# A gated-delta-rule layer on TensorE: the first unit starts without its zero state, DMA issues move from ScalarE to SyncE, the step table is replaced, and the state update becomes two 64-row products

### What is the reference?

```python
# per head; v head h uses q/k head h // 2; CHUNK = 64 tokens at a time
G = cumsum(g); decay = exp(G_i - G_j) for j <= i
m = strict lower(beta * (k k^T) * decay)
u, w = solve(I + m, [v * beta, k * beta * exp(G)])
v_new = u - w @ S
o = (q * exp(G)) @ S + ((q k^T) * decay) @ v_new
S = S * exp(G_last) + (k * exp(G_last - G))^T @ v_new
```

### What was edited?

Six edits. Unit 0 has no seq1: seq2 multiplies `TT` with `bv` itself, seq3's sums are copied to S and `on`, the memset of S goes, and seq1 waits for the sample group's state only at unit 9. The transfers of swap and fetch are issued by SP, swap before sub 2's load of the next turn, fetch behind `lanes_in`. The table of places is new for nearly all steps. `vnd` goes: the state update is two products of 64 rows each, one per head, into F[0] and F[1].

```diff
-LANES_OUT_AT, LANES_IN_AT = 5, 11
+SWAP_AT, LANES_OUT_AT, LANES_IN_AT = 2, 5, 11
...
-                "seq1": [10.01, 33.01, 38.01, 42.01, 45.04, 56.01, 62.02, 67.01, 73.03, 81.02],
...
+                "seq1": [32.06, 39.02, 47.04, 52.01, 56.03, 62.01, 69.01, 77.03, 86.01],
...
+            def swap(turn):
+
+                wait(sp, kkq_took.after(turn, 2, ago=1))
+                wait(sp, os_sum.after(turn, SAMP, ago=1))
+                sp.dma_start(kqk[:, :, 0:2, :], kq[:, :, 1:3, :]).then_inc(swapped.sem, 16)
+                sp.dma_start(kqk[:, :, 2, :], kq[:, :, 0, :]).then_inc(swapped.sem, 16)
+                for h in range(2):
+                    r = slice(C * h, C * h + C)
+                    sp.dma_start(QK[r, :, C - C * h:P - C * h], QKc[r]).then_inc(swapped.sem, 16)
+
+            def fetch(p):
+
+                for src, dst, sig in ((scratch["G"], dec, g_in), (scratch["beta"], bdec, b_in)):
+                    for h in range(2):
+                        sp.dma_start(dst[64 * h:64 * h + 64, :], src[bass.ds(2 * p + h, 1), :].broadcast_to([64, NPAD])
+                                     ).then_inc(sig.sem, 16)
...
                 for n in range(SUBS):
+                    if n == SWAP_AT and turn.behind:
+                        swap(turn)
                     if n == LANES_OUT_AT and turn.behind:
                         lanes_out(turn)
                     if n == LANES_IN_AT:
                         lanes_in(turn)
+                        if turn.split:
+                            fetch(p + 1)
...
                     elif what == "seq1":
                         c, = a
-                        if c == 0 or c == SAMP:
-                            wait(pe, s_zero.after(turn))
+                        if c == SAMP:
                             wait(pe, s_in.after(turn))
-                        if c == 0:
-                            wait(pe, swapped.after(turn, ago=1))
-                        if c > 0:
-                            wait(pe, s_made.after(turn, c - 1))
-                        elif not (turn.fixed and p == 1):
-                            wait(pe, s_made.after(turn, SAMP, ago=1))
+                        wait(pe, s_made.after(turn, c - 1))
...
-                        nc.tensor.matmul(F[1][:, 0:HD], TT[:, c, :], Rr[:, :], start=True, stop=True
+                        nc.tensor.matmul(F[1][:, 0:HD], TT[:, c, :], Rr[:, :] if c else bv[:, 0, :], start=True, stop=True
                                          ).then_inc(vn_sum.sem, 1)
...
                         nc.tensor.matmul(F[0][:, 0:HD], QK[:, c, :], vn[:, :], start=True, stop=True)
-                        nc.tensor.matmul(F[0][:, HD:3 * HD], kc[:, c, :], vnd[:].rearrange("p h v -> p (h v)"),
-                                         start=True, stop=True).then_inc(os_sum.sem, 1)
+                        for h in range(2):
+                            r = slice(C * h, C * h + C)
+                            m = nc.tensor.matmul(F[h][:, HD:2 * HD], kc[r, c, :], vn[r, :], start=True, stop=True)
+                        m.then_inc(os_sum.sem, 1)
...
-                        nc.scalar.activation(vn[:], F[1][:, 0:HD], ACT.Copy)
-                        for h in range(2):
-                            r = slice(64 * h, 64 * h + 64)
-                            m = nc.scalar.activation(vnd[r, h], F[1][r, 0:HD], ACT.Copy)
-                        m.then_inc(vn_made.sem, 1)
+                        nc.scalar.activation(vn[:], F[1][:, 0:HD], ACT.Copy).then_inc(vn_made.sem, 1)
...
+                        if c == 0:
+                            if again:
+                                wait(dve, o_turned.after(turn, 2, ago=1))
+                                wait(dve, s_out.after(turn, ago=1))
+                            for h in range(2):
+                                nc.vector.tensor_copy(S[:, 0, h], F[h][:, HD:2 * HD])
+                            nc.vector.tensor_copy(on[:, 0], F[0][:, 0:HD]).then_inc(s_made.sem, 1)
+                            continue
```

More of the change, by code:

```diff
@@ L194 @@
 PAIR_PLACES = {
[L195 to L217, removed]
[5 rows of a table removed]
[L223 to L227, removed]
@@ new lines @@
+                "split": [1.02, 2.01, 3.01, 21.01, 22.01, 32.02, 46.01, 55.02, 61.01, 67.02, 73.01, 80.01, 89.03,
+        95.02],
+                "evac": [3.03, 32.04, 49.03, 67.01],
+                "tap": [4.01, 18.01, 19.01, 21.02, 32.05, 35.01, 35.02, 36.01, 56.01, 63.01, 64.01, 66.01, 74.03,
+        77.02, 78.01, 79.01],
+                "conv": [26.01, 38.01, 67.03, 80.03],
+                "silu": [26.02, 39.01, 70.01, 86.02],
+                "square": [30.01, 47.01],
+                "sumsq": [32.03, 47.03],
+                "root": [38.02, 47.02],
+                "recip": [39.03, 39.04, 47.05, 50.01],
+                "zevac": [94.01, 95.04],
+                "tab_f": [1.01],
+                "kqn": [54.02],
+                "decay": [3.02],
+                "kkq": [56.02, 56.04, 58.01],
+                "mx": [81.01],
+                "chain": [89.01],
+                "knat": [90.02, 91.01, 95.03],
+                "vnat": [88.01, 92.03, 95.01],
+                "tab": [0.01],
[5 rows of a table added]
+                "square_o": [37.02, 41.01, 49.01, 49.04, 59.02, 67.04, 74.04, 77.01, 89.02, 92.01],
+                "states": [96.01],
+                "osq": [59.01, 80.04, 92.02],
+                "otr": [74.01, 86.03, 93.01],
+                "put": [96.02],
@@ L262, in pair_order @@
         "conv": tiles, "silu": tiles, "square": qk, "sumsq": qk, "root": qk, "recip": [(t, e) for t in range(2) for e in range(2)],
-        "zevac": [(4,), (5,)], "fetch": once,
+        "zevac": [(4,), (5,)],
         "tab_f": once, "kqn": once, "decay": once, "kkq": groups, "mx": once, "chain": once, "knat": groups, "vnat": groups,
-        "swap": once,
-        "tab": once, "inv5a": once, "inv5b": once, "seq1": units, "seq2": units, "seq3": units, "square_o": units,
+        "tab": once, "inv5a": once, "inv5b": once, "seq1": units[1:], "seq2": units, "seq3": units, "square_o": units,
         "states": once, "osq": groups,
@@ L722, in body @@
                 if not turn.front:
+                    swap(turn)
                     lanes_out(turn)
                     return
+                if turn.fixed and p == 0:
+                    fetch(p)
                 column = [P * p, OFF_K + P * p, OFF_V + 2 * P * p, OFF_V + 2 * P * p + P,
@@ L883, in body @@
                         c, = a
-                        wait(pe, r_made.after(turn, c))
                         if c == 0:
@@ L1015, in body @@
                         wait(act, r_made.after(turn, c))
-                        if c == 0:
+                        if c == 1:
                             wait(act, tables.after(turn))
-                        wait(act, s_made.after(turn, c, back=1))
+                        wait(act, s_made.after(turn, c - 1))
                         for h in range(2):
@@ L1182, in body @@
                         wait(dve, ks_sum.after(turn, c))
-                        if c == 0:
+                        wait(dve, vn_sum.after(turn, c - 1))
+                        if c == 1:
                             wait(dve, bv_made.after(turn, 2, ago=1))
-                        wait(dve, vn_sum.after(turn, c, back=1))
-                        if c == 0:
                             wait(dve, tables.after(turn))
@@ L1196, in body @@
                         wait(dve, os_sum.after(turn, c))
+                        if c == 0:
[6 more added lines that the diff above has]
+                            continue
                         wait(dve, oq_made.after(turn, c))
-                        if c == 0 and again:
-                            wait(dve, o_turned.after(turn, 2, ago=1))
                         i = 1 if c == SAMP else 0
```

35 lines of the change are left out of this document (11 added, 24 removed), and 8 rows, old and new, of tables (LAST_PAIR_PLACES, PAIR_PLACES).

### Where does the old version spend its time?

The page is one execution under the profiler, slowest core; times in us unless marked ns, Lnnn a source line. Parts: engine busy times, 40 slices in busy tenths (PEclk is TensorE's granted clock), DMA queues, the critical chain, the costliest instruction groups (busy, mean ns, idle before and its releaser), DMA issues. The chain is left out here.

```text
span 3824.3 us, 69960 instructions
## 1 busy us (share of the span) xinstructions
PE 3540.3 (93%) x25665; PEld 3359.6 (88%) x25665; DVE 2154.5 (56%) x3519; ACT 1512.2 (40%) x3241; POOL 723.1 (19%) x1050
## 2 busy tenths in 40 slices
PE   5899999998999999999879999699999999999799
PEld 3888898998888998889868999499999999999699
DVE  4566666766666766666633222465666666666422
ACT  4344444544544544444432111233333333333322
POOL 0342444432344433344400000000000000000000
PEclk8999999999999999999989999899999999999899
DMA  3423333223343323333225333333333333332443
GB/s 113 109 74 97 95 101 97 78 77 96 93 102 97 92 70 89 95 95 102 58 84 151 107 100 106 92 97 101 93 91 98 94 99 93 92 98 79 126 121 96
DMA packets 686030, 367.92 MB, mean 96 GB/s; under 512 B 135027, under 2 KB 654054, under 8 KB 685382
## 3 DMA queue, kind: packets, MB, share of 16 engines
q1 hardware_dynamic: 531318, 273.69, 26.2%
q10 hardware_dynamic: 154624, 93.02, 9.1%
HBM read 296.54 MB, written 49.13 MB: 90 GB/s over the span
## 5 line engine op out<-in xcount | busy, mean ns | idle before, releaser
L816 PE MATMUL main<-xh,w_hi 128*128 128x280 f32 x3072 | 729.1, 320 | 15.0 <-DVE w_lo L1069 11.4
L816 PE MATMUL main<-xh,w_lo 128*128 128x280 f32 x3072 | 661.0, 297 | 0.0
L816 PE MATMUL main<-xl,w_hi 128*128 128x280 f32 x3072 | 660.4, 297 | 0.0
L816 PEld LDWEIGHTS main<-xh,w_hi 128*128 128x128 f32 x3072 | 508.0, 196 | 25.9 <-issue 12.5
L816 PEld LDWEIGHTS main<-xh,w_lo 128*128 128x128 f32 x3072 | 504.4, 195 | 0.0
L816 PEld LDWEIGHTS main<-xl,w_hi 128*128 128x128 f32 x3072 | 502.9, 194 | 0.0
L1792 PE MATMUL b_main<-xh_b,b_w_hi 128*128 128x280 f32 x2048 | 472.4, 312 | 12.2 <-DVE b_w_lo L1997 12.2
L1792 PE MATMUL b_main<-xh_b,b_w_lo 128*128 128x280 f32 x2048 | 434.2, 293 | 0.0
L1792 PE MATMUL b_main<-xl_b,b_w_hi 128*128 128x280 f32 x2048 | 432.5, 293 | 0.0
L1069 DVE TENSOR_TENSOR w_lo<-w_raw,w_hi 128x1024 fp32r<-128x1024 f32 x192 | 272.8, 1421 | 141.2 <-ACT w_hi L922 140.9
L1792 PEld LDWEIGHTS b_main<-xh_b,b_w_hi 128*128 128x128 f32 x2048 | 328.1, 191 | 23.9 <-issue 12.3
(11 more groups left out here) (273 smaller groups left out, 6257.0 us busy)
## 6 DMA issues: line engine op xcount, KB each, us to landing
w_raw<-in_a_w_in SPq DMA_DIRECT2D x192, 512.0 KB, 4.0
a_w_raw<-in_a_w_out SPq DMA_DIRECT2D x64, 512.0 KB, 4.0
b_w_raw<-in_kv_w SPq DMA_DIRECT2D x64, 512.0 KB, 4.1
b_w_raw<-in_b_w_in SPq DMA_DIRECT2D x64, 512.0 KB, 4.0
y_w_raw<-in_b_w_out SPq DMA_DIRECT2D x32, 512.0 KB, 5.6
kqk<-kq ACTq DMA_DIRECT2D x16, 640.0 KB, 5.5
o<-ot ACTq DMA_DIRECT2D x16, 560.0 KB, 3.6
a_o_raw<-o SPq DMA_DIRECT2D x32, 280.0 KB, 4.3
```

The source lines that it names most:

```text
L816: m = nc.tensor.matmul(main[2 * (t % 2) + h][:, 0:HALF], hi[:, n % SPLIT_RING, k, :], x[:, KSUB * (n % 2) + k, h * HALF:(h + 1) * HALF], s ...
```

### What were the times without the change?

| | us |
|---|---|
| median of 3 runs | 3824.38 |
| lowest, highest | 3803.47, 3829.73 |
| the profiled execution, its own time | 3826.11 |
| its span | 3824.3 |
| PE busy | 3540.3 (93%) |
| DVE busy | 2154.5 (56%) |
| ACT busy | 1512.2 (40%) |
| POOL busy | 723.1 (19%) |

### What did the forecast say?

PE, busy in 93% of the span, bounds the kernel with its work, idle time and low clock. Terms -45 - 7 - 28 - 25 - 20 - 8 + 2 + 10 = -121 us gave 3705 profiled, 3703 us median; range 3655 to 3780.

### What happened to the run time?

Faster: a run takes 3.7% less time than it did.

The changed kernel takes 3678.28 us (median of 4 runs, 3676.13 to 3684.30) against 3827.06 us for the kernel before on the same chip: a ratio of 0.9625, 95% interval 0.9583 to 0.9667 (the two medians alone give 0.9611). The forecast was 3703 us, in a range of 3655 to 3780. The profiled execution took 3684.3 us, with a span of 3682.5 us.

A forecast was written before the change was run, and what follows sets the result against it.

The forecast's parts named there:

- The wait at k10: PE's wait for the sample group's state at unit 0's seq1 goes: -45 us, and -17 of clock dips.
- Swap: With swap off ACT, PE's 33.6 us wait at otr shrinks to 0.4 us a turn: -28, and -8 of clock.
- SP: Loads of subs 2 to 4 queue behind swap on SP, yet sub 2's weights come early enough: covered, 0.
- rival C: SP becomes the bound: sub 2's weights land late, PE waits at k16; 3853 us at 10 us too late; chance 0.05.
- The clock: Dips behind the state wait (-17) and most behind otr (-8) go, -25 us; inv5's dips, about 30 us, stay.
- Two products and no `vnd`: State update: two 64-row products near no gain, -8 us; ACT's saved 0.54 us per unit cuts small waits, -20.
- rival A: The two products cost more than the one, emptying the array twice a unit: +54 instead of -8, 3765 us; chance 0.12.
- The table: New places leave `T1s` 2.4 us of slack at inv5a: steady turns 0, last turn +2; other unseen waits +10.
- rival B: Chain too late: PE waits for `T1s` at inv5a, 3758 us, chance 0.10; at 8 us too late no gain, 0.05.

The follow-up runs named there:

- the one-product kernel: Changed kernel with the old table, and one product of 256 columns over `vnd` instead of the two of 64 rows: 3715.15 us, 0.9676 of the kernel before.
- the one in which `T1s` is late: Changed kernel with split 3 at k17 and one product over `vnd`, for which only the update waits, by its own signal: 3695.03 us, 0.9644 of the kernel before.

### Why was the prediction right?

By its classes, over the two profiled spans: PE's idle time (span less busy) was to fall by 81 us net, and fell by 82, from 284.0 to 202.0. The clock was to give back 25 us and gave 48 (one less PEclk over the span: 149.8 us before, 101.9 after), 44 of them in the eleven turns. PE's own work was to fall by 15 us and fell by 12. So 142 us between the two profiles for a forecast of 121, and a turn of 102.7 us where about 105 was named.

That the sum came so near is in part luck, since the terms missed by more and with both signs: the first two edits were to bring 105 us (waits, seq1 and clock) and brought 124 (116 to 133); of the rest the products were to bring 28 and brought 0 to 16, and the table was to cost 12 and brought 13 to 28.

- **The wait at k10** (-45, and -17 of clock): 62 in all, 75 by itself; right, but not the first edit's alone. Two of the edits take it, each by itself, and the sum was right because it was counted once. The prediction put fetch at 0 for where it goes; what it cost where it stood, ahead of the state's read on ACT, it did not ask.
- **Swap** (-28, and -8 of clock): 48 us measured, the otr wait 2.9 us in all.
- **SP** (covered, 0): right; sub 2's split began 7.4 us behind k0, and rival C never showed. What ACT had stood for ahead of that split, 5.5 us, was the store of the old state, not the load.
- **The clock**: the term that was mis-sized, "inv5 stays where it is, and so do its dips, about 30 us in all". In the eleven turns the granted clock is 1.00 throughout. The old table has one kstep between inv5a and inv5b, the new one two, and it is the table that matters: on the new one every kernel loses nothing, but for the one in which `T1s` is late, while on the old one the one-product kernel loses 1.24 us a turn though neither the state's wait nor otr's is left. There, in a turn where the clock falls, inv5b starts at 1283.28 behind a small wait, and the windows read

```profile
1282.00:1284.00 2.00, 1.82 (x16) 1.60 (x15) 0.13 (x1) 1.49 (x3) 0.00 (x0) 1.00 0.20 37
1284.00:1286.00 2.00, 2.00 (x17) 2.00 (x17) 0.00 (x0) 0.71 (x2) 0.00 (x0) 0.83 0.76 225
1286.00:1288.00 2.00, 2.00 (x10) 2.00 (x10) 0.00 (x0) 0.75 (x4) 0.00 (x0) 0.50 0.00 0
```

  so the new table took away dips that the prediction left standing, some 19 us by that kernel, most of what the table brought. The prediction counted the move of inv5a for the chain's slack alone. That it is the distance between inv5a and inv5b that does it was not tried alone.
- **Two products and no `vnd`** (-8 and -20): the first has the wrong sign, +0.19 us a unit and so about +30, nearer to rival A than to the value taken; L916 and its follower lie at 0.42 and 0.37 us, inside the 0.3 to 0.5 that was named, and just under the 0.43 that was to tell of overlap. The passes start in twos from the first on, where the prediction let only the middle two lie beside each other, and yet nothing is gained. The second was larger in turn, since `vnd`'s waits lie partly under modelled ends. Together they brought 0 to 16 us for 28.
- **The table** (+12): it brought 13 to 28 us, although the waits that it was charged with came to more than 12: 17.5 us for `w_lo` at k24 and 14 more for `T1s` than before (26.8 for 5.0 and 7.6). Of slack 2.4 us were to be left for `T1s`, and with inv5a possible 2.4 us behind the issue, 4.4 less 2.4 is 2.0. That is near by luck: the chain did not keep its length, as rival B had it, but went from 52.0 to 54.9 us, and the time from `Tl`'s issue to `T1s`'s from 5.9 to 3.1. The last turn's wait grew by 5.6 us for 2.

The Trainium skill, TensorEngine Tiling (Array Packing), Tiling Modes, names a drain at a change of mode. The runs agree that a change of height costs, and put it at 0.10 us ahead of the pair and 0.07 behind it. The starts some 4 ns apart that the Trainium skill names in TensorE: Matmul & The Clock Gate, Part 3, show here as 7 ns in all 160 units. But no time is gained: four half-height passes and what follows them take 0.42 and 0.36 us from start to start, four of full height 0.37 and 0.34 (medians).

### What carries over to other kernels?

Before a wait is priced, look at what stands ahead of the awaited transfer in its own queue: one number of a table, which put a read ahead of four others, gave half of what six edits did. Count a wait once where two edits remove it, and split the measured turn into idle time, clock and own work before the parts are explained, because the clock here gave back more than half as much as the waits. When the waits of a loop are gone, the next one is the loop's slowest chain: a kernel that saved PE 1.3 us a turn lost more to a wait and a low clock, since the chain beside it had grown by 1.7. So look at both ends of the slack, PE's way and the chain's length.

### What was not expected of the hardware?

- DVE and POOL hold each other up. A split of 1.22 us lasted 3.30 beside POOL's 2.53 us operation, and POOL's multiplication of 0.59 us lasted 1.46 beside a split; the chain from `M`'s issue to `Tl`'s took 52.0 us before and 54.9 after, where DVE is busy for 40.1 us beside it and not 36.0. The Trainium skill, SBUF — State Buffer, "SBUF: two separate sides", says that a DVE operation with two SBUF inputs and a GpSimd operation that reads SBUF exclude each other for a whole instruction; the rows agree, the split ending 1.08 us behind POOL's operation in every turn in which it begins during it.
- Two full-height products of 128 columns cost PE 0.02 us more than one of 256 (1.19 for 1.17), the second weight load included, where two half-height ones cost 0.19 more.
- On the new table a wait of 1.2 us at inv5a took the clock to 0.50 for some 10 us; without the wait the same 32 small passes leave it at 1.00.
